# Wide moving operand in the up and down products of block one: one 512-column product in place of two of 256, and the halves added afterwards

## The diff under test

High and low inputs now lie next to each other (`x_both`, `ff_both`), so that one matmul of 512 moving columns under the high weights gives high by high in the bank's columns 0 to 255 and high by low in columns 256 to 511. The matmul under the low weights stays at 256 columns. The two halves must then be added. For down, VectorE adds the second half to `x` and then the first. For up, ScalarE copies the second half to SBUF (`up_lo_part`), and VectorE adds that to the first half before the norm's factor. A semaphore is also renamed.

```diff
+        def wide_product(out, page, at, both, k, last_k):
+            slot, cols = page % SLOTS, slice(at * P, (at + 1) * P)
+            def high():
+                return mm(out[:, :], w_hi[:, slot, cols], both[:, :, k, :], start=k == 0, stop=k == last_k)
+            def low():
+                return mm(out[:, 0:T], w_lo[:, slot, cols], both[:, 0, k, :], start=False, stop=False)
+            if k == 0:
+                high()
+                return low()
+            low()
+            return high()
...
+                        if stage == "up":
+                            last = wide_product(out, page, k, x_both, k, KT - 1)
+                            continue
...
-                    for n_, (w, y) in enumerate(products(page, ff_hi, ff_lo)):
-                        last = mm(out[:, 0:T], w[:, at * P:(at + 1) * P], y[:, k, :], start=k == 0 and n_ == 0,
-                                  stop=k == FT - 1 and n_ == 2)
+                    last = wide_product(out, page, at, ff_both, k, FT - 1)
...
+        def up_lo_part(b):
+            act.wait_ge(S("page_done"), PAGE0["up"] + b + 1)
+            A_(lo_part[:, b % 2, :], bank_of("up", b)[:, T:2 * T], ACT.Copy).then_inc(S("up_lo_in"), 1)
+
         for b in range(N_UP):
             if b >= 3:
                 high_ahead(PAGE0["up"] + b)
+            up_lo_part(b)
             up_centre(b)
             if b % 2 and b >= 3:
                 up_high((b - 3) // 2)
             if b % 2:
                 up_gate((b - 1) // 2)
...
+            step(tt_(x[:, j, :], bank_of(stage, j)[:, T:2 * T], x[:, j, :], ALU.add))
             tt_(x[:, j, :], bank_of(stage, j)[:, 0:T], x[:, j, :], ALU.add).then_inc(S(stage + "_out"), 1)
...
-            tt_(up_h[b % HU], bank_of("up", b)[:, 0:T], norm_at[2][2], ALU.mult).then_inc(S("up_out"), 1)
+            both = bank_of("up", b)
+            dve.wait_ge(S("up_lo_in"), b + 1)
+            step(tt_(up_h[b % HU], both[:, 0:T], lo_part[:, b % 2, :], ALU.add))
+            tt_(up_h[b % HU], up_h[b % HU], norm_at[2][2], ALU.mult).then_inc(S("up_out"), 1)
```

More of the change, by code:

```diff
@@ L105 @@
 B_ACT = numbered("lora_act lora_taken kk_sq ka_up gate_taken kk_root exp_to exp_from exp_before fac_exp vtok_taken bktok_taken near_copied "
-                 "pp0 pp1 pp2 pp3 placed pp32 dd32 pp64 dd64 g0 u0 y0 g1 u1 y1 qk_root gn_root z0 z1 log0 log1 exp0 exp1 sbo "
+                 "pp0 pp1 pp2 pp3 placed pp32 dd32 pp64 hn_high dd64 g0 u0 y0 g1 u1 y1 qk_root gn_root z0 z1 log0 log1 exp0 exp1 sbo "
                  "mexp0 mexp1 mexp2 mexp3 mem_flip mem_out")
@@ L280, in build @@
     early_hi += [w_hi[:, 0, :], w_hi[:, 1, :]]
-    x_hi, x_lo = (sb(n, [P, KT, T], F32R) for n in ("x_hi", "x_lo"))
+    x_both = sb("x_both", [P, 2, KT, T], F32R)
+    x_hi, x_lo = x_both[:, 0, :, :], x_both[:, 1, :, :]
     first_hi = [w_hi[:, 0, :], w_hi[:, 1, :]] + first_hi
@@ L290, in high_room @@
         return w_hi[:, page % SLOTS, :]
-    ff_space = [nc.sbuf_tensor(n, [P, FT, T], F32R) for n in ("ff_hi", "ff_lo")]
-    ff_hi, ff_lo = (m.__enter__()[:, :, :] for m in ff_space)
+    ff_space = nc.sbuf_tensor("ff_both", [P, 2, FT, T], F32R)
+    ff_both = ff_space.__enter__()[:, :, :, :]
+    ff_hi, ff_lo = ff_both[:, 0, :, :], ff_both[:, 1, :, :]
     space2, at2 = room("arena_ffn", 8192)
@@ L297, in build @@
     up_h = [bank[5 + i][:, 0:T] for i in range(HU)]
-    up_s, glu = bank[4][:, 0:T], at2(2816, 2, T)
+    up_s, glu, lo_part = bank[4][:, 0:T], at2(2816, 2, T), at2(5888, 2, T)
     norm_at += [(at2(3328, KT, T), at2(5376, T), at2(5632, T))]
     space2.__exit__(None, None, None)
-    for m in reversed(ff_space):
-        m.__exit__(None, None, None)
+    ff_space.__exit__(None, None, None)
     _, at3 = room("arena_block2", ARENA - 2 * SLOTS * PAGE - 2 * KT * T)
@@ L483, in first_pages @@
                             pe.wait_ge(S(ready[0]), ready[1] + k + 1)
+                        if stage == "up":
+                            last = wide_product(bank_of(stage, b), page, k, x_both, k, KT - 1)
+                            continue
                         for n_, (w, y) in enumerate(ways):
@@ L746, in _ @@
         linear("mv", memn, by_token=True)
-        pe.wait_ge(S("hn_high"), 1)
+        pe.wait_ge(S("b_act"), B_ACT["hn_high"])
         linear("gate0", hn_hi, hn_lo_early, part=(0, 1))
@@ L1346, in _ @@
         act.wait_ge(S("norm_out"), 1)
-        A_(hn_hi, hn, ACT.Copy).then_inc(S("hn_high"), 1)
+        A_(hn_hi, hn, ACT.Copy).then_inc(S("b_act"), 1)
         take("mk", mk, part=(0, 1))
@@ L2100, in _ @@
         last.then_inc(S("b_dve"), 1)
-        dve.wait_ge(S("hn_high"), 1)
+        dve.wait_ge(S("b_act"), B_ACT["hn_high"])
         tt_(hn_lo, hn, hn_hi.bitcast(F32), ALU.subtract).then_inc(S("b_dve"), 1)
```

## The program it belongs to

```python
def conv_ffn(x, g, w_up, conv_w, conv_b, w_down):   # w_up 1024 x 5632, w_down 2816 x 1024
    h = rms_norm(x, g) @ w_up
    t = h.shape[1]
    hp = jnp.pad(h, ((0, 0), (CONV_W - 1, 0), (0, 0)))
    acc = conv_b + hp[:, 0:t] * conv_w[0]
    for i in range(1, CONV_W):
        acc = acc + hp[:, i:i + t] * conv_w[i]
    gate, val = jnp.split(acc, 2, axis=-1)
    return (jax.nn.silu(gate) * val) @ w_down
...
        x = x + conv_ffn(x, norm2_g[l], w_up[l], conv_w[l], conv_b[l], w_down[l])
```

## Baseline

| what | value |
|---|---|
| time, median of 3 runs | 1359.57 us (1356.64 to 1361.98) |
| the profiled execution, its time | 1355.61 us |
| its span in the profile | 1353.8 us |
| TensorE (PE) busy | 1259.5 us, 93% of the span |
| VectorE (DVE) busy | 818.7 us, 60% |
| ScalarE (ACT) busy | 680.1 us, 50% |
| GpSimd (POOL) busy | 571.1 us, 42% |
| share of the chain that ended last | PE 59%, DMA 27%, ACT 6%, DVE 5% |
| granted TensorE clock, mean | 0.996 of full |

### One profiled run, no edit

One profiled execution on the slowest core, in us unless ns is written; L12 is line 12 of the kernel. 1 busy time (PEld: TensorE's weight loads), 2 busy tenths in 40 slices (PEclk: granted clock), 3 DMA queues, 4 the chain that ended last, 5 costly groups with the idle time before them and its releaser, 6 DMA issues.

```text
span 1353.8 us, 21687 instructions
## 1 busy us (share of the span) xinstructions
PE 1259.5 (93%) x8350; PEld 904.4 (67%) x8350; DVE 818.7 (60%) x1859; ACT 680.1 (50%) x1508; POOL 571.1 (42%) x385
## 2 busy tenths in 40 slices
PE   9999999999999999999999998888989888888786
PEld 7988988989999999987896443333434333433232
DVE  5876003473478763467247777666677676667755
ACT  4832233745676665653335654445554445554544
POOL 1100043327888888720014444444444444444342
PEclk9999999999999999999999999999999999999999
DMA  7433232335555555555739999999999999999997
GB/s 267 139 112 97 95 109 79 127 137 167 178 177 182 187 187 187 171 191 200 261 122 423 421 421 422 421 422 421 421 422 421 421 422 421 422 421 421 422 421 300
DMA packets 67935, 381.02 MB, mean 281 GB/s; under 512 B 7552, under 2 KB 7552, under 8 KB 35200
## 3 DMA queue, kind: packets, MB, share of 16 engines
q0 software_dynamic: 37296, 268.45, 47.8%
q1 hardware_dynamic: 29664, 107.84, 23.8%
q10 hardware_dynamic: 880, 3.41, 0.6%
HBM read 378.63 MB, written 1.05 MB: 280 GB/s over the span
## 4 chain that ended last, share of the span: by engine, by line
PE 59%; DMA 27%; ACT 6%; DVE 5%; issue 2%; POOL 1%; SPq 0%; POOLq 0%; DVEq 0%; ACTq 0%
DMA arena_block<-in_experts,arena_block 26%; PE bank L467 23%; PE bank L1092 10%; PE bank L503 5%; PE bank L521 3%; PE bank L465 2%; DVE arena_block L2480 2%; PE bank L1016 2%; PE bank L889 2%; PE bank L1116 1%; PE bank L485 1%; DMA const<-in_const 1%; ACT arena_block L1702 1%; PE bank L1026 1%; PE bank L566 1%
## 5 line engine op out<-in xcount | busy, mean ns | idle before, releaser
L1092 PE MATMUL bank<-arena_block 128*128 128x512 f32 x1012 | 486.5, 611 | 82.1 <-ACT arena_block L1702 80.5
L2617 POOL DMA_INDIRECT arena_block<-in_experts,arena_block x253 | 273.7, 1082 | 466.4 <-PE bank L1092 331.5
L2480 DVE SCALAR_TENSOR_TENSOR arena_block<-arena_block 128x1024 f32<-128x1024 f32 x256 | 314.0, 1227 | 188.9 <-DMA arena_block<-in_experts,arena_block 184.9
L1092 PEld LDWEIGHTS bank<-arena_block 128*128 128x128 f32 x1012 | 178.4, 190 | 350.1 <-ACT arena_block L1702 212.2
L2594 POOL TENSOR_TENSOR w_lo<-ring,w_hi 128x1024 fp32r<-128x1024 f32 x100 | 242.8, 2450 | 85.0 <-ACT w_hi L1200 84.7
L1696 ACT ACTIVATE arena_block<-arena_block 128x1 f32<-128x1 f32 x256 | 75.1, 294 | 279.7 <-DVE arena_block L2480 279.4
L1200 ACT ACTIVATE w_hi<-ring 128x1024 fp32r<-128x1024 f32 x119 | 125.2, 1053 | 51.9 <-PE bank L503 28.8
L467 PE MATMUL bank<-x_hi,w_hi 128*128 128x256 f32 x384 | 109.0, 284 | 0.0
L467 PE MATMUL bank<-x_hi,w_lo 128*128 128x256 f32 x384 | 108.7, 283 | 0.0
L467 PE MATMUL bank<-x_lo,w_hi 128*128 128x256 f32 x384 | 108.7, 283 | 0.0
L1702 ACT ACTIVATE arena_block<-const,arena_block 128x128 f32<-128x128 f32 x256 | 102.7, 401 | 8.3
(11 more groups left out here) (537 smaller groups left out, 2418.0 us busy)
## 6 DMA issues: line engine op xcount, KB each, us to landing
ring<-in_pages SPq DMA_DIRECT2D x175, 512.0 KB, 3.4
wq_pages<-in_pages SPq DMA_DIRECT2D x16, 512.0 KB, 4.6
arena_block<-in_experts,arena_block POOLq DMA_INDIRECT x259, 14.9
arena_block<-in_pages SPq DMA_DIRECT2D x8, 512.0 KB, 6.9
arena_mix<-in_memT ACTq DMA_DIRECT2D x1, 1024.0 KB, 8.9
arena_block<-in_subkT ACTq DMA_DIRECT2D x1, 1024.0 KB, 6.3
const<-in_const SPq DMA_DIRECT2D x1, 974.5 KB, 13.1
out_tok<-arena_block SPq DMA_DIRECT2D x3, 256.0 KB, 7.4
```

The source lines that it names most:

```text
L1092: last = mm(bank[2 * tt + j][:, :], diag[:, slot, :], uv[slot][:, D + j * 512:D + (j + 1) * 512], start=start, stop=stop)
L2480: stt(uv[s][:, 0:D], uv[s][:, 0:D], 1.0, htok[:, tt, :], ALU.mult, ALU.mult, accum_out=e_act[:, s:s + 1])\
L2617: nc.gpsimd.indirect_dma_start(out=uv[slot], out_offset=None, in_=A["experts"], in_offset=bass.IndirectOffsetOnAxis(ap=eidx[:, n:n + 1], a ...
```

## On the chip

Run time went up by 2.2%.

The changed kernel takes 1388.82 us (median of 5 runs, 1385.79 to 1390.72) where the kernel before takes 1359.57: ratio 1.0221, 95% interval 1.0197 to 1.0245, 29 us slower, clear of noise. The forecast was 1391 us, in a range of 1378 to 1407.

The account below looks back on a forecast made before the run. ScalarE's round with VectorE, about 7.2 us per pair against TensorE's 5.76, was to bound up; down would end near 588 instead of 557 us, nothing given back later: 31 us slower, 1391 us, range 1378 to 1407.

Parts of the forecast that it names:

- The round, 7.1 to 7.2 us per pair: In up, ScalarE's in-order loop with VectorE: 7.1 us per pair of tiles, about 7.2 with port waits, against TensorE's 5.76.
- From there to the end: Last up tile taken at about 530 us, last low part 4.5 us later, down ending near 588 instead of 557.
- the 154 us: Up's span from first take, about 376 us, to last up tile taken, about 530 instead of 494 us.
- The seven eighths of down: Part of down remaining after the last low part: 54 us instead of 55.4.
- what the wide product saves: TensorE in up and down: 0.36 to 0.347 us per k-step, 7 us over 528 steps.
- banks: In up, TensorE comes to wait for banks, as the ScalarE and VectorE round exceeds its 5.76 us per pair.
- Port waits of VectorE: In up, they bring the round from 7.1 to about 7.2 us; longer ones could add 10 us more.
- The other side: ScalarE and VectorE overlap more, keeping TensorE's pace: only 7 us saving shows, 1353 us; faster by over 0.5%: 0.08.

## Looking back

### Why the prediction was right

**The main cause, outright.** The copy that ScalarE makes of the bank's second half stands in its list right in front of the middle tap of the same tile, and between the two VectorE must add and multiply. ScalarE makes no use of that time: 1.07 us of idle time per tile, 47.3 us over the 44. With the copy (0.37 us), that makes its round for a pair of tiles 7.09 us long where TensorE needs 5.6 to 5.8, and up runs at ScalarE's round: 22 pairs at 1.33 us more than the 5.76 of before are 29 us. With only this copy and add put on top of the old matmuls the kernel took 1388.9 us, as long as the whole change (1388.8); with up undone and down kept it took 1355.6. With a copy of the same size that nobody waits for, and no add, it took 1351.4, so the amount of ScalarE's work is not the cause.

**The round, 7.1 to 7.2 us per pair.** The forecast added it from the rows of ScalarE before the change, start to start: middle tap over weights to copy 1.4, copy to next middle tap 1.4, twice each, middle tap to the copy that makes the high part 1.23, and from there over the silu to the weights 0.63. Measured 7.09: copy to middle tap was 1.44 and 1.43 us, middle tap to the high part 1.23. This term carried the result, and it was right because the order of every list was followed, not the sum of the work: by work alone ScalarE is at 24 of 40 us in up, and was no candidate.

**From there to the end.** The forecast had the last up tile taken at about 530 us, and down ended near 588 instead of 557. In the profile the last take is at 530.7 and down ends at 592.1, in an execution in which up began 4.4 us later. Up and down took 30.7 us more (forecast 31), and what follows gave 0.9 us back. The median moved by 29 us. That 30.7 and 31 agree so closely is partly luck, since three terms were off and nearly cancel. From the first take (380.6 us) to the last passed 150.1 us, not 154: the first tiles went faster than the round, and the round was 7.09 and not the 7.16 that the 154 us stand for. The last low part ended 6.6 us behind the last take, not 4.5 (before it had been 6.1), and TensorE waited for it. The seven eighths of down took 54.9 us, not 54.

**The step that was mis-sized: what the wide product saves.** The forecast took 0.347 us per k-step in place of 0.36, 7 us over 528. It supposed that a fixed part of each matmul goes with it, one in three per k-step. In down a k-step takes 0.353 us (22 of them in 7.77), which saves 1.2 us; in up, where it was seen at TensorE's own pace, an output tile takes 2.796 us in place of 2.88, 3.7 us over 44. Together 5 us. With the copy not waited for and no add, the kernel as a whole was 6 us faster than before (ratio 0.9956, 0.9942 to 0.9970). In the changed kernel the part in up was hidden by the waits, so that this error did not show in the sum, apart from the 0.9 us in down.

**What TensorE waits for was named wrongly.** The forecast said banks. The list of waits has none for banks; TensorE waits for GpSimd's low weights, which wait for ScalarE's high weights, made once per tile in the same slow round. The price is the same, since both follow ScalarE's round. GpSimd is not the cause: with its subtraction cut from 2.4 to 0.74 us the kernel still took 1388.9 us.

**Port waits of VectorE**, that is its waits behind GpSimd. The forecast left up to 10 us for longer ones. In the round of the changed kernel they cost nothing: the low part took 0.62 us and VectorE was idle for 0.52 us behind it. Before, it had taken 2.02 us in the median, while TensorE set the pace. The last low part was held, for 2.33 us in place of 0.42, and as TensorE waited for it, some 1.9 us of the sum are its (an estimate, the difference of the two). In the round such waits came up as soon as ScalarE's was taken away. With the copy moved in front of the high weights the round fell to only 6.76 us (1379.6 us in all), since the low part, a subtraction of two SBUF tiles, then stood behind GpSimd's running subtraction for 1.84 us. With GpSimd's subtraction shortened as well, copy, add and wide product all fitted, and the time was 1354.6 us, 0.2% under the kernel before (ratio 0.9982, 0.9967 to 0.9996). That is a kernel with part of the low weights left out, so it shows the cause and is no version to use. No complete kernel with the wide product in up was as fast as the one before.

**The other side.** The strongest way out was that ScalarE and VectorE would overlap enough, 1353 us. In the kernel as changed they cannot: at that point of the list each has nothing to do but to wait for the other. Where the overlap was made possible and GpSimd's work was cut, the time did come down to 1354.6 us.

### What to carry to other kernels

Before an operation is moved to an engine with idle time, write down that engine's list for one period in order, with every wait that another engine must answer in between, and compare the length of that round with the pace of the engine that bounds the stage; a busy share of 60% does not tell it. If two engines must hand a value back and forth, put other work of the first between its two ends, and look then at what the second engine stands behind. Where the list of waits names an engine, ask whom that engine waits for: here TensorE's waits bore GpSimd's name, and shortening GpSimd's work by two thirds changed nothing.

### What the runs showed of the hardware

VectorE's low part, a subtraction that reads two SBUF tiles, was held while GpSimd's subtraction of SBUF tiles ran. At 128x256 it took 0.42 us with GpSimd idle. It took 1.84 us when it started 0.83 us behind the start of a subtraction of 2.47 us, and with GpSimd's work cut to a quarter it was back at 0.42. The convolution's taps, with one input in PSUM and one full tile in SBUF, took 0.48 us in the same moments. The Trainium skill's page "SBUF — State Buffer", section "Who interferes with whom", says that a VectorE instruction with two SBUF inputs contends with a GpSimd instruction that reads SBUF. It calls the ports that they share an exclusive lock, and says that the order of issue decides who blocks. The traces here agree: the operation ended 0.2 us behind the end of the subtraction that was running when it began (GpSimd's spans are rough).

At full granted clock (1.00) a matmul of 512 fp32r columns was followed by the next after 0.23 us, and two of 256 columns took 0.24 (0.12 each): nearly the whole cost goes with the columns. The Trainium skill's page "TensorE: Matmul & The Clock Gate", section "Back-to-back issue gap", gives about 131 ns as the sustained spacing at 512 columns; in these streams the trace shows 0.23 us, so here that figure does not hold. The section's gap for a single matmul, about 216 ns, comes nearer.

The granted clock dipped where nothing was changed. In the changed kernel's execution it was 0.83 from 100 to 110 us and again from 230 to 240, while before it was 1.00 in both. The stretch from 100 to 110 us, before and after:

```profile
100.00:110.00 10.00, 8.98 (x306) 8.00 (x307) 7.00 (x14) 3.25 (x5) 0.00 (x0) 1.00 0.29 88
```

```profile
100.00:110.00 10.00, 8.13 (x172) 7.48 (x170) 6.38 (x13) 1.33 (x2) 0.00 (x0) 0.83 0.18 56
```

The second line is the changed kernel's. In a mean over 10 us, 0.83 is part of the stretch at the lower of the two levels, 1.2 GHz. In both TensorE had short idle times in the stretch (8.98 and 8.13 us busy). Up's first matmul began at 366.5 to 371.0 us in the eight profiled executions, with the same work ahead of it in all. So one execution's span can differ by 4 us from another's without a cause in the change, and a difference of that size needs the timed rounds.

The dip from 230 to 240 us is not what made up late: four other executions had it as well, and in three of them up began at 366.5 to 366.9 us, as it did in the kernel before, which had no such dip. The three in which up began late are those whose clock dipped before 120 us: 0.83 from 50 to 60 us (up from 368.7), 0.83 from 50 to 60 and 0.89 from 100 to 110 (up from 369.8), and 0.83 from 100 to 110 (up from 371.0). That is a pattern over eight executions and not a test; what makes one execution dip and another not was not tried.
